# A two-layer decoder trunk: first projections under the load of x, and attention's filling work taken from one schedule

## What was changed

In layer 0 the chunks of x are loaded with gates: a chunk waits for one of the weight tiles, and the first weight tile waits for part of chunk 0. Each chunk is normalized and projected (q, k, v of pair 0, and k, v of pair 1 as well) before the next chunk's projections; the statistics of the next chunk are put in after two of the five projections. The reciprocal root, spread over the partitions, is copied to SBUF (bca) before the scaling reads it. In attention, m1_schedule takes all filling work from one queue, ordered by the step in which its result is due, and deals it out over the 160 steps by an estimate of the room in each. The evictions of a projection, the block sums of k and the gate's matmuls are put off by one to two steps, and some later uses are put off further. The block sums leave gate_a.

```diff
...
-def m1_plan():
-
-    segs = []
-    ut = [(g, c) for g in (3, 2, 1, 0) for c in range(NCH)]
-    cnt = [(0, 0, 2), (0, 0, 2), (0, 0, 2), (3, 3, 4)]
+def m1_steps():
+    steps = []
     for m in range(4):
-        us = [[("u",) + ut.pop(0) for _ in range(n)] for n in cnt[m]]
-        nxt = m + 1 if m < 3 else None
-        w0 = [("gA", m, 2)]
-        if m > 0:
-            w0.append(("q", m, 3))
-        if nxt:
-            w0 += [("v", nxt, 0), ("v", nxt, 1)]
-        w0 += us[0][:1] + [("gA", m, 3)] + us[0][1:]
-        if nxt:
-            w0.append(("v", nxt, 2))
-        w1 = []
-        if nxt:
-            w1 += [("v", nxt, 3)] + [("k", nxt, c) for c in range(NCH)]
-        w1 += us[1]
-        w2 = [("q", nxt, c) for c in range(3)] if nxt else []
-        w2 += us[2]
-        segs.append((w0, w1, w2))
-    return segs
+        for c in range(NCH):
+            for h in range(2):
+                t = []
+                for p in range(2 * c):
+                    t.append([(2 * p, 0, 512, 0), (2 * p + 1, 512, 512, 0)])
+                t.append([(4 * c, 0, 512, 0), (4 * c + 1, 512, 384, 128), (4 * c + 3, 896, 128, 384)])
+                t.append([(4 * c + 2, 0, 256, 256)])
+                steps += [(m, c, h, k == 0, k == len(t) - 1, seg) for k, seg in enumerate(t)]
+    return steps
+FIRST = (0, 4, 12, 24)
+LAST = (3, 11, 23, 39)
+NSTEP = 160
+LEAD = [[k + (c,) for c in range(NCH) for k in (("q", 0), ("k", 0), ("v", 0)) + more] for more in ((("k", 1), ("v", 1)), ())]
+POS = 2
+RATIO = 1.43
+
+def m1_schedule(l):
+
+    steps = m1_steps()
+    tasks = []
+    for m in range(4):
+        for c in range(NCH):
+            gate = 13 if c >= 2 else 1
+            for kind in "qkv":
+                if (kind, m, c) in LEAD[l]:
+                    continue
+                free = 40 * (m - 1) + (LAST[c] if kind == "q" else 0) if m else -1
+                if kind != "q" and m:
+                    free = 40 * (m - 1) + 1
+                due = 40 * m + FIRST[c] - (gate if kind != "v" else 1)
+                if kind == "k" and c < 2:
+                    due = 40 * m - 2
+                tasks.append([due, max(free, 0), (kind, m, c)])
+            if c >= 2:
+                tasks.append([40 * m + FIRST[c] - 11, max(0, 40 * (m - 1) + LAST[c] if m else 0), ("gA", m, c)])
+    for i, g in enumerate((3, 2, 1, 0)):
+        for c in range(NCH):
+            if ("u", g, c) not in LEAD[l]:
+                tasks.append([200 + 4 * i + c, 0, ("u", g, c)])
+    cost = lambda t: 0.4 if t[0] == "gA" else 1.8
+    total = sum(cost(t[2]) for t in tasks)
+    act = [0.2 + 0.83 * sum(x[2] for x in s[5]) / 1024.0 for s in steps]
+    pe = [0.67 * sum(x[2] for x in s[5]) / 1024.0 for s in steps]
+    room = [max(0.05, RATIO * a - p) for a, p in zip(act, pe)]
+    k = total / sum(room)
+    plan = {}
+    spent, target = 0.0, 0.0
+    cur = None
+    for s in range(-1, NSTEP):
+        out = []
+        if s >= 0:
+            target += room[s] * k
+        while True:
+            if cur is None:
+                avail = sorted(t for t in tasks if t[1] <= s)
+                must = bool(avail) and avail[0][0] <= s + 1
+                if not avail or s < 0 or not (must or spent + 0.22 <= target):
+                    break
+                t = avail[0]
+                tasks.remove(t)
+                cur = [t, 0]
+            must = cur[0][0] <= s + 1
+            if not (must or spent + 0.22 <= target):
+                break
+            task = cur[0][2]
+            out.append((task, cur[1]))
+            cur[1] += 1
+            spent += 0.4 if task[0] == "gA" else 0.45
+            if task[0] == "gA" or cur[1] == 4:
+                cur = None
+        target = max(target, spent - 0.6) if s < 0 else target
+        plan[s] = out
+    if tasks or cur:
+        raise ValueError("left over: %r" % (tasks,))
+    return plan
...
+        def pump(limit=10 ** 6):
+            while nl[0] < limit and nl[0] < len(order) and (nl[0] < RING or released[nl[0] - RING]):
                 i = nl[0] % RING
                 src, nk = source(order[nl[0]])
-                S.dma("pool", sl_ring[i], ring[i][:, 0:nk, :], src, writes=[R_ring[i]])
+                S.dma("pool", sl_ring[i], ring[i][:, 0:nk, :], src,
+                      reads=R_x[0][5:6] if nl[0] == 0 else (), writes=[R_ring[i]])
                 nl[0] += 1
...
+        def load_x(c):
             for j in range(4):
                 S.dma("sp", S.slot("x%d_%d" % (c, j)), xs[:, c, 2 * j:2 * j + 2, :], x_d[c, :, 2 * j:2 * j + 2, :],
-                      writes=[R_x[c][2 * j], R_x[c][2 * j + 1]])
+                      reads=[R_ring[2 * c]] if c else (), writes=[R_x[c][2 * j], R_x[c][2 * j + 1]])
+
+        load_x(0)
         S.op("dve", lambda e: e.memset(btok[:, :, :, :], 0.0), writes=R_btok)
         S.op("dve", lambda e: e.memset(ksb[:, :, :, :], 0.0), writes=R_ksb)
+        S.op("dve", lambda e: e.memset(ksum[:, :, :], 0.0), writes=R_ksum)
+        pump(3)
+        S.dma("pool", sl_oh, kz[64:72, :, :, :], oh_d, writes=flat(R_k))
+        S.dma("pool", S.slot("wpl"), wpl[:, :, :, :], w_pool_d, writes=[R_wpl])
+        for c in range(1, NCH):
+            load_x(c)
+            pump(3 + 2 * c)
         pump()
...
+        def norm_spread(c, b):
             i = c % 2
 
             def fn(e):
@@ -450,14 +521,25 @@
                                    start=True, stop=True)
                 return ins
             S.op("pe", fn, reads=[R_rstd[i], R_pv], writes=[PB[b]])
...
+        def first_squares(c):
+            for j in range(4):
+                S.op("act", lambda e: e.activation(sqa[:, 2 * j:2 * j + 2, :], xs[:, c, 2 * j:2 * j + 2, :], AF.Square),
+                     reads=R_x[c][2 * j:2 * j + 2], writes=R_sqa[2 * j:2 * j + 2])
...
+            def settle():
+                for tag in ("ev6", "ev7", "bs"):
+                    run_due(tag)
...
-            nb = [0]
-            for c in range(NCH):
-                for kind in ("q", "k", "v"):
-                    b = nb[0] % 6
-                    nb[0] += 1
-                    if kind == "v":
-                        proj_v(l, 0, c, b)
-                    else:
-                        w, rw = W(l, kind, 0)
-                        mm8(b, w, rw, c)
-                        if kind == "q":
-                            evac_q(c, b, ("act", "act"))
-                        else:
-                            evac_k(c, b, 0, ("dve", "dve"))
-                    if c == 3 and kind != "v":
-                        rel(l, kind, 0)
-                if c < len(tail):
-                    tail[c]()
...
-                    later(2, "um", True, um)
+                    later(6, "um", True, um)
...
+            def block_sums(st):
+                for h in range(2):
+                    S.op("dve", lambda e: e.tensor_copy(ksb[0:64, st, h, :], ksum[h * 64:(h + 1) * 64, st, :]),
+                         reads=[R_ksum[st]], writes=[R_ksb[st]])
...
-                    later(2, "gB%d" % c, True, lambda: gate_b(m, c))
+                    later(3, "gB%d" % c, True, lambda: gate_b(m, c))
...
+                    def wait():
+                        settle()
+                        later(2, "gA%d" % t[2], True, lambda: gate_a(t[1], t[2]))
+                    return [(0.4, wait)]
...
                     if kind == "u":
-                        u_done(m, c, b, now[0] >= 120)
+                        settle()
+                        run_due("ud")
+                        if c == 3:
+                            rel(l, "u", m)
+                        late_u = now[0] >= 120
+                        later(1, "ev%d" % b, False, lambda: u_done(m, c, b, late_u))
                         return
                     if c == 3:
                         rel(l, kind, m)
                     if kind == "q":
-                        evac_q(c, b, ("dve", "act"))
+                        later(1, "ev%d" % b, False, lambda: evac_q(c, b, QE))
                     else:
-                        evac_k(c, b, m % 2, ("dve", "act"))
+                        later(1, "ev%d" % b, False, lambda: evac_k(c, b, m % 2, QE))
+                        if c >= 2:
+                            later(2, "bs", False, lambda: block_sums(m % 2))
                 return [(0.45, lambda k=k: part(k)) for k in range(4)]
...
+            def lead(k, task):
+                kind, m, c = task
+                b = k % 6
+                if kind == "v":
+                    proj_v(l, m, c, b)
+                    return
+                w, rw = W(l, kind, m)
+                for i in range(0, 8, 2):
+                    mm8_part(b, w, rw, c, i, i + 2)
+                if kind == "q":
+                    evac_q(c, b, ("act", "act"))
+                elif kind == "k":
+                    evac_k(c, b, m, ("act", "act") if l == 0 else ("dve", "dve"))
+                if c == 3:
+                    rel(l, kind, m)
+
+            if l == 0:
+                first_squares(0)
```

(152 more changed lines are left out.)

7 lines of the change are left out of this document (2 added, 5 removed).

## The computation

```python
# x (8, 2048, 1024), 2 layers, 8 heads of 64, key blocks of 256, top-3 blocks
for layer in range(DEPTH):
    h = rms_norm(x, norm_mix_g[layer])
    q, k, v, u, gates = jnp.split(h @ w_in[layer], splits, axis=-1)
    y_a = moba_attention(q, k, v) @ w_branch_a[layer]     # own block, causal, and the 3 best past blocks
    y_b = multiscale_pool(u, w_pool[layer], pool_scale[layer]) @ w_branch_b[layer]
    g = sigmoid(gates)
    x = x + (g0 * y_a + g1 * y_b) @ w_out[layer]
    h = rms_norm(x, norm_ffn_g[layer])
    x = x + conv_gated_mlp(h, w_up[layer], conv_w[layer], conv_b[layer], w_down[layer])
return rms_norm(x, norm_final_g)
```

## Baseline

| what | value |
|---|---|
| median time | 2075.25 us (2074.87 to 2077.33) |
| profiled execution: its own time, span of the slowest core | 2076.59 us, 2075.5 us |
| TensorE busy (PE) | 1879.0 us, 91% of the span |
| VectorE busy (DVE) | 1260.3 us, 61% |
| ScalarE busy (ACT) | 826.2 us, 40% |
| chain that ended last | PE 81%, DVE 6%, issue 5%, ACT 4%, DMA 2% |
| granted TensorE clock of the cores | 0.981 to 0.984 |

### Its profile

The page is one execution under the profiler, slowest core; times in us unless marked ns, Lnnn a source line. Parts: engine busy times, 40 slices in busy tenths (PEclk is TensorE's granted clock), DMA queues, the critical chain, the costliest instruction groups (busy, mean ns, idle before and its releaser), DMA issues.

```text
span 2075.5 us, 32261 instructions; the slowest of 8 cores (2067.5 to 2075.5 us)
## 1 busy us (share of the span) xinstructions
PE 1879.0 (91%) x12086; PEld 948.3 (46%) x12288; DVE 1260.3 (61%) x1720; ACT 826.2 (40%) x995; POOL 124.9 (6%) x240
## 2 busy tenths in 40 slices
PE   1878877999999999999988887799999999999997
PEld 1645544444444444444455554444444444444443
DVE  2744555333578748768774554633346884894887
ACT  3466556222334314224436555532223440440442
POOL 1000000000010000000010000000000000000000
PEclk9999999999999999999999999999999999999998
DMA  9100110222132222222140010013222232222214
GB/s 227 19 13 4 27 16 12 31 42 36 16 57 36 41 41 33 39 42 32 20 59 12 7 27 8 14 21 46 31 31 42 41 41 36 35 38 41 39 19 163
DMA packets 38664, 79.62 MB, mean 38 GB/s; under 512 B 4320, under 2 KB 8544, under 8 KB 38496
## 3 DMA queue, kind: packets, MB, share of 16 engines
q0 software_dynamic: 33760, 60.39, 19.9%
q1 hardware_dynamic: 4752, 17.15, 2.5%
HBM read 129.51 MB, written 8.39 MB: 66 GB/s over the span
## 4 chain that ended last, share of the span: by engine, by line
PE 81%; DVE 6%; issue 5%; ACT 4%; DMA 2%; SPq 1%; DVEq 0%; POOL 0%; ACTq 0%; POOLq 0%
PE ps L463 41%; PE ps L976 14%; PE ps L468 5%; PE ps L919 5%; PE ps L757 4%; ACT Pt L774 3%; PE ps L791 3%; PE ps L863 3%; PE ps L860 3%; PE ps L502 2%; DMA xs<-xt 2%; DVE hs L458 1%; SPq L152 1%; PE ps L448 1%; PE ps L432 1%
## 5 line engine op out<-in xcount | busy, mean ns | idle before, releaser
L463 PE MATMUL ps<-hs,ring 128*128 128x512 bf16 x3880 | 873.0, 382 | 16.7 <-DVE hs L458 9.4
L463 PEld LDWEIGHTS ps<-hs,ring 128*128 128x128 bf16 x3968 | 389.6, 98 | 485.4 <-issue 26.2
L774 ACT ACTIVATE Pt<-ps 128x1024 bf16<-128x1024 f32 x320 | 277.4, 894 | 82.2 <-PE ps L757 51.4
L976 PE MATMUL ps<-hid,ring 128*128 128x512 bf16 x1378 | 304.9, 379 | 1.6
L955 DVE SCALAR_TENSOR_TENSOR tg<-ps,pv,tg 128x1024 f32<-128x1024 f32 (+2 forms) x176 | 225.7, 1282 | 75.9 <-ACT tg L951 66.7
L951 ACT ACTIVATE tg<-ps,pv 128x1024 f32<-128x1024 f32 x88 | 106.1, 1205 | 333.7 <-PE ps L463 333.7
L955 DVE SCALAR_TENSOR_TENSOR tv<-ps,pv,tv 128x1024 f32<-128x1024 f32 (+2 forms) x176 | 225.2, 1280 | 13.2 <-ACT tv L951 4.0
L976 PEld LDWEIGHTS ps<-hid,ring 128*128 128x128 bf16 x1408 | 137.1, 98 | 163.6 <-issue 0.6
L468 PE MATMUL ps<-hs,ring 128*128 128x512 bf16 x580 | 172.4, 392 | 20.7 <-DVE ub L592 7.9
L757 PE MATMUL ps<-qz,kz 72*128 72x512 bf16 (+3 forms) x640 | 184.0, 358 | 0.0
L951 ACT ACTIVATE tv<-ps,pv 128x1024 f32<-128x1024 f32 x88 | 106.0, 1204 | 194.9 <-PE ps L463 194.9
(11 more groups left out here) (81 smaller groups left out, 1414.3 us busy)
## 6 DMA issues: line engine op xcount, KB each, us to landing
ring<-w_up POOLq DMA_DIRECT2D x88, 256.0 KB, 3.9
ring<-w_in POOLq DMA_DIRECT2D x64, 256.0 KB, 4.7
xs<-xt SPq DMA_DIRECT2D x16, 512.0 KB, 27.5
yt<-yst SPq DMA_DIRECT2D x16, 512.0 KB, 2.6
ring<-w_down POOLq DMA_DIRECT2D x32, 224.0 KB, 3.6
ring<-w_ab POOLq DMA_DIRECT2D x16, 256.0 KB, 4.9
ring<-w_out POOLq DMA_DIRECT2D x16, 256.0 KB, 4.6
ring<-w_down POOLq DMA_DIRECT2D x16, 256.0 KB, 3.9
```

The costliest lines, as they stand in the source:

```text
L463: S.op("pe", lambda e: [e.matmul(bank(b), w[:, kc, :], hs[:, c, kc, :], start=(kc == 0), stop=(kc == 7)) for kc in range(8)][-1], reads=[r ...
L774: S.op("act", lambda e: e.activation(Pt[:, pi, 0:n], ps[:, sl * 1024:sl * 1024 + n], AF.Exp, scale=0.125), reads=[PB[2 * sl], PB[2 * sl + ...
L976: S.op("pe", lambda e: [e.matmul(bank(b), w[:, kc, :], hid[:, kc, c * 512:(c + 1) * 512], start=(kc == 0), stop=(kc == nk - 1)) for kc in ...
```

## Forecast, written ahead of the run

TensorE was taken to bound the kernel nearly everywhere except the start and the attention, which the change touches. 16 us (start and layer 0) plus 24 (both attentions), less 5 for extra waits, gave 35 us: 2040 us, range 2012 to 2076.

## On the chip

New time over old: 0.9666, so faster.

The changed kernel takes 2006.26 us (median, 2005.49 to 2007.6) against 2075.32: the ratio is 0.9666, with a 95% interval of 0.9649 to 0.9683. It is 69 us faster, twice what was forecast and outside the range. Kernel times here are medians over the executions in which neither die ran more than 1% longer than the other at a lower granted clock.

The account below looks back on a forecast made before the run.

Parts of the forecast that it names:

- evictions would no longer stand ahead of an exponential: Attention, both layers: together with filling work dealt evenly by due step, about 12 us a layer gained.
- the even dealing: Attention, both layers: filling work comes evenly by due step; with the evictions' change, about 12 us a layer.
- a fifth to a quarter: Attention, both layers: share of TensorE's 58 us idle that evictions and dealing would take, about 12 us a layer.
- less 5 in all for new waits: Attention: some gain returns as waits for banks 6 and 7; 5 us taken off the sum of 40.
- the first three chunks are projected under the load: Start: only statistics, scaling and five projections remain behind the last chunk; attention begins at about 77 to 79, 4 us gained.
- Its own terms (54.9, 11 and 9): Start: last x lands before 54.9 us, then statistics and scaling about 11, five projections about 9; attention at 77 to 79.
- The eight projections moved out of layer 0: Layer 0's attention: pair 1's k and v projections, some 15 us of TensorE, leave for the load, where TensorE is idle.
- The strongest way to the other side: Attention: late evictions keep two banks full, about 100 filling projections stall half a microsecond each, 50 us; 2090 us; slower 0.16.

## Review

### Why the prediction was wrong

**The main cause.** The kernel became 69 us faster because ScalarE's evictions of the filling projections no longer hold up the exponentials behind them. Before, ScalarE took the second half of each q and k eviction, at once: in layer 1 it stood idle for 43.9 us, until TensorE had finished the projection or VectorE had evicted the first half, and the softmax's next exponential stood behind it. Now the eviction comes a step later and ScalarE's half first, and the idle time is 1.2 us. Layer 1's attention, from first to last exponential, went from 272.6 to 229.4 us. With all of the eviction handling put back and the new schedule kept it took 271.0; with only the one step of delay of evictions and block sums taken out, 248.7; with only VectorE's half first, 253.6. Layer 0's attention went from 271.4 to 222.8 us, and to 254.4 with all of the eviction handling put back; about 10 us of that last difference are a lower granted clock (0.94 against 0.98), and the two single edits cost only 10 and 9 us there, so what makes up the rest in layer 0 stays open.

**The mechanism was named, its size was not.** The prediction said that evictions would no longer stand ahead of an exponential, and gave that together with the even dealing "a fifth to a quarter" of the 58 us that TensorE idles in each layer: 12 us a layer, less 5 in all for new waits. This is the step that failed: the term was mis-sized, and in layer 1 it is 43 us. It was sized from TensorE's waits, where the row for Pt held 28.7 us, and by a share that no row gave. The row that comes near the size is ScalarE's: the idle time before its evictions, 43.9 us in layer 1, which can be read before any change. Half of it (23.3 us) is the wait for VectorE's half, which the change removes by a swap of two words in one line; the prediction did not speak of it. It did not count the clock either: of the 39.1 us by which TensorE's stretch in layer 1 shrank, 7.3 are busy time, at a mean granted clock of 0.97 instead of 0.95.

**The even dealing was credited with a part that it does not have alone.** With filling work dealt out by due step and the evictions as before, layer 1 took 271.0 us, as before. With the evictions put off, the new dealing gives 2 to 8 us in layer 1 over the old order and windows, and 10 to 14 in layer 0, of which 8 to 12 are a lower granted clock in the run with the old order.

**The start went the other way.** The step "the first three chunks are projected under the load" failed: 4 us were to be gained, 17 were lost (first scores at 99.17 instead of 81.95). Chunk 1's last squares ran at 41.3 us, since its load waits behind weights, and after it each chunk took 17.0 us: scaling on VectorE, then on ScalarE the next chunk's squares, the evictions of three projections and the root, then its spread and copy, one after the other, with the five projections beside them. So in the new start, too, side work stands in ScalarE's queue ahead of what sets the pace (three evictions, 3.9 us, ahead of the root). Without the gates, the first scores came at 88.5, so the gates are about 10 us of it. The sum had only what is behind the last x to land; it took for granted that each chunk lands in time, and that its chain is shorter than the load. Its own terms (54.9, 11 and 9) also add up to 75, or 77 with a load 2 us later, and not to the 77 to 79 that it gave.

**The eight projections moved out of layer 0** were counted as 12 us (15, less 3 for waits for Pt) and are worth 5 to 8: with the start of the kernel before and the new attention, layer 0 took 227 to 231 us against 222.8. What takes the rest was not separated. With the old start put back the kernel took 2000.0 us against 2006.3, so the new start as a whole gives nothing and probably costs about 6.

**The strongest way to the other side** was that late evictions keep the two banks full and stall TensorE by 50 us. It did not come: TensorE's waits before the matmuls of the q, k and u projections in layer 0 were 10.9 us before and are 4.0 after, and before those of v 2.5 and 0.3.

So the sum in the profiled executions is 17 at the start, about -7 for the projections moved, -42 and -43 for the eviction handling and the dealing in the two layers, and 4 elsewhere, or -71, where 35 us less had been forecast. That the forecast had the sign right is due to the evictions alone: of its other terms the start went the other way and the moved projections gave about half.

### What to carry to other kernels

Where one engine's queue holds both a chain that sets the pace (here the exponentials) and side work that can be late (evictions), read the idle time just before the side work on that engine: what stands there bounds roughly what putting the side work later is worth. Here 43.9 us of idle time stood against 43.2 us gained in layer 1, but that they are so near is partly chance, since the 43.2 hold some microseconds of higher clock and of the new dealing: with VectorE's half first alone, 33.8 us of idle time cost 24.2, and with the evictions at once alone, 20.0 cost 19.3. When two engines evict one bank in turn, the one that the critical chain needs goes first. And before counting on projections under a load, follow one chunk through its own chain on every engine: here it took 17.0 us a chunk, and the gates on the loads brought the second chunk about 9 us later (last squares at 41.3 us, and at 32.2 without gates).

### What the runs showed of the hardware

That ScalarE starts nothing behind an eviction that still waits is seen in each of these traces (1.12 us idle, then the eviction, then the exponential). The Trainium skill, "PSUM — Partial Sum Buffer", section "Engine vs sequencer instructions", says that the queues of ScalarE and VectorE are strictly first in, first out; the traces agree.

The two halves of an eviction lie in partitions 0 to 63 and 64 to 127 of one bank, and the kernel runs them one after the other (VectorE from 1136.04 for 0.68 us, ScalarE from 1136.81 in the kernel before). The Trainium skill, "PSUM — Partial Sum Buffer", section "PSUM bank collisions raise a hardware error", says that two engines may access one bank at the same time when they are in different quadrants of 32 partitions. By that rule the halves could overlap; no run here shows it.

TensorE's clock fell in the new start. Windows of 10 us of the kernel after (columns as in the earlier trace rows):

```profile
30.00:40.00 10.00, 0.00 (x0) 0.00 (x0) 0.00 (x0) 3.17 (x3) 0.00 (x0) 0.57 1.06 245
40.00:50.00 10.00, 5.11 (x62) 5.02 (x63) 2.05 (x4) 4.18 (x7) 0.00 (x0) 0.50 1.00 288
```

TensorE had nothing to do from 30 to 40 us, and from 40 to 50 the granted clock was 0.50, the 1.2 GHz level: there a v projection took 3.62 us where it takes 1.95 at full clock (2.4 GHz). The old start, with TensorE busy for less of the load (12.2 us from 20 to 60 us, against 21.0) but with all its projections in one row after it, ran them at a granted clock of 1.00.
